# Second layer's projections: 512 weight columns as moving operand for query-key and value chunks, one PSUM bank per token block, and the first two weight units split by row tile

**Profile.** How to read it: one execution, slowest core, us unless ns; L and a number is a source line. 1 busy time by engine, 2 the same in 40 slices (tenths; PEclk the granted TensorE clock), 3 DMA queues, 4 the chain that set the end, 5 groups by cost and what they waited for, 6 DMA issues and landing times.

```text
span 1334.4 us, 16873 instructions
## 1 busy us (share of the span) xinstructions
PE 1187.6 (89%) x6472; PEld 866.7 (65%) x6472; DVE 729.4 (55%) x1447; ACT 576.7 (43%) x1269; POOL 836.8 (63%) x509
## 2 busy tenths in 40 slices
PE   7999999988987878878778778778999999999999
PEld 7998999974433323333333333334999999999998
DVE  5834035379767585766758576546788713311111
ACT  7386555443323232234222232234676465544442
POOL 7596568865654554454545545541887658788885
PEclk9899999998999998899989999999999999999999
DMA  8433445559999999999999999998643335455542
GB/s 256 158 127 127 151 149 202 194 196 402 425 426 427 424 427 425 425 426 426 426 425 426 425 426 427 426 426 315 219 158 127 127 127 190 159 190 188 190 158 95
DMA packets 138416, 381.86 MB, mean 286 GB/s; under 512 B 8544, under 2 KB 99680, under 8 KB 105568
## 3 DMA queue, kind: packets, MB, share of 16 engines
q0 software_dynamic: 36864, 268.45, 48.0%
q1 hardware_dynamic: 100000, 112.25, 25.4%
q10 hardware_dynamic: 1472, 0.09, 0.1%
HBM read 379.72 MB, written 1.05 MB: 285 GB/s over the span
## 4 chain that ended last, share of the span: by engine, by line
PE 57%; DMA 33%; DVE 3%; POOL 3%; ACT 2%; issue 1%; SPq 0%; ACTq 0%; DVEq 0%
PE ps L665 36%; DMA rows_w<-peer_rows_in,arena 32%; PE ps L903 9%; PE ps L1073 4%; PE ps L1026 2%; POOL rows_w L624 2%; DVE rows_w L2027 1%; PE ps L977 1%; DMA ring<-w_in_in 1%; ACT wgt L1371 1%; POOL w_lo L441 1%; PE ps L725 0%; ACT diag L1380 0%; PE ps L700 0%; PE ps L711 0%
## 5 line engine op out<-in xcount | busy, mean ns | idle before, releaser
L441 POOL TENSOR_TENSOR w_lo<-ring,w_hi 128x1024 fp32r<-128x1024 f32 x206 | 503.7, 2463 | 185.3 <-ACT w_hi L433 185.0
L903 PE MATMUL ps<-arena,diag 128*128 128x512 f32 x448 | 229.6, 664 | 94.3 <-ACT diag L1380 94.3
L433 ACT ACTIVATE w_hi<-ring 128x1024 fp32r<-128x1024 f32 x206 | 211.5, 1056 | 133.2 <-PE ps L665 98.6
L624 POOL DMA_INDIRECT arena<-peer_rows_in,arena x112 | 131.3, 1172 | 184.8 <-PE ps L903 171.7
L665 PE MATMUL ps<-hT_hi,w_hi 128*128 128x256 f32 x816 | 235.6, 289 | 3.9 <-POOL w_lo L441 3.9
L903 PEld LDWEIGHTS ps<-arena,diag 128*128 128x128 f32 x448 | 90.0, 209 | 228.8 <-ACT diag L1380 129.0
L665 PE MATMUL ps<-hT_hi,w_lo 128*128 128x256 f32 x816 | 232.7, 285 | 0.0
L665 PE MATMUL ps<-hT_lo,w_hi 128*128 128x256 f32 x816 | 232.7, 285 | 0.0
L903 PE MATMUL ps<-rows_w,diag 128*128 128x512 f32 x508 | 229.9, 600 | 2.4 <-ACT diag L1380 2.4
L2027 DVE CUSTOM_DVE_ANT_0 rows_w<-rows_w,arena 128x1024 f32<-128x1024 f32 x128 | 155.7, 1223 | 114.2 <-DMA rows_w<-peer_rows_in,arena 114.1
L624 POOL DMA_INDIRECT rows_w<-peer_rows_in,arena x128 | 162.4, 1269 | 71.1 <-PE ps L903 53.8
(11 more groups left out here) (400 smaller groups left out, 1751.8 us busy)
## 6 DMA issues: line engine op xcount, KB each, us to landing
ring<-w_in_in SPq DMA_DIRECT2D x45, 1024.0 KB, 5.1
ring<-w_ffn_gate_in SPq DMA_DIRECT2D x11, 1024.0 KB, 5.1
ring<-w_ffn_up_in SPq DMA_DIRECT2D x11, 1024.0 KB, 5.2
ring<-w_ffn_down_in SPq DMA_DIRECT2D x11, 1024.0 KB, 4.9
ring<-w_out_in SPq DMA_DIRECT2D x8, 1024.0 KB, 4.9
ring<-w_branch_attn_in SPq DMA_DIRECT2D x4, 1024.0 KB, 5.0
ring<-w_branch_mlstm_in SPq DMA_DIRECT2D x4, 1024.0 KB, 4.9
ring<-peer_w_query_in SPq DMA_DIRECT2D x4, 1024.0 KB, 4.9
```

The source lines that it names most:

```text
L433: act.activation(hi_of(n, u)[:, t, 0:cols], raw_half(n, g)[:, t, 0:cols], ACT.Copy).then_inc(sem("hi_ready"), 1)
L441: pool.tensor_tensor(lo_of(n, u)[:, t, 0:cols], raw_half(n, g)[:, t, 0:cols], hi_of(n, u)[:, t, 0:cols].bitcast(F32), ALU.subtract).then_i ...
L624: pool.indirect_dma_start(pick_row(k, 0, 2 * D), None, a["peer_rows"], bass.IndirectOffsetOnAxis(ap=idx[:, g // PH, j:j + 1], axis=0)).the ...
L903: ins = pe.matmul(acc[:, c, :], diag[:, p % 4, :], pick_row(p % TOPK, D + c * CW, CW), start=False, stop=True, skip_group_check=True)
```

**Timings so far.**

| what | value |
|---|---|
| time, median of 3 runs | 1337.56 us (1336.19 to 1338.99) |
| profiled execution: time, span | 1336.16 us, 1334.4 us |
| granted TensorE clock, mean | 0.967 |
| busy: PE, PEld | 1187.6 us (89%), 866.7 us (65%) |
| busy: DVE, ACT, POOL | 729.4 us (55%), 576.7 us (43%), 836.8 us (63%) |
| chain that ended last | PE 57%, DMA 33%, DVE 3%, POOL 3% |

**Computes.**

```python
def hybrid_layer(x, norm1_g, w_in, q_norm_g, k_norm_g, lb, hg_norm_g, w_branch, w_out,
                 norm2_g, w_gate, w_up, w_down):
    xn = rms_norm(x, norm1_g)
    proj = xn @ w_in
    q_sb, k_sb, v_sb, q_hg, f_hg, i_hg, g_hg, gate_sb, gate_hg = split_cols(proj, IN_SIZES)
    q = rms_norm(heads(q_sb), q_norm_g)
    k = rms_norm(heads(k_sb), k_norm_g)
    o_sb = stick_breaking_attention(q, k, heads(v_sb))
    o_hg = hgrn2_mixer(q_hg, f_hg, i_hg, g_hg, lb, hg_norm_g)
    y_sb = o_sb @ w_branch[:SB_WIDTH]
    y_hg = o_hg @ w_branch[SB_WIDTH:]
    mixed = jax.nn.sigmoid(gate_sb) * y_sb + jax.nn.sigmoid(gate_hg) * y_hg
    h = x + mixed @ w_out
    hn = rms_norm(h, norm2_g)
    return h + (jax.nn.silu(hn @ w_gate) * (hn @ w_up)) @ w_down
```

**Patch.** The halves of the `qk`, `v` and `hv` chunks are cut by rows instead of columns: four row tiles of all 512 columns, in units of two row tiles. A new function multiplies them, with 512 weight columns as moving operand and one bank for each token block, so that a chunk fills two banks over its two halves. ScalarE empties a bank per token block after the chunk, the first at a mark set when block 0 is done. The first two units of the second layer are split into upper and lower parts in two pieces each, one for every two row tiles here, and the first DMA piece is two row tiles of 512 columns. The transposed tokens go to other banks (`XBANK`); where only the index of a bank changes from `t // 2` to `XBANK[t // 2]` a further time, the diff is cut.

```diff
@@ -52,6 +52,7 @@
 NATT = len(ATT_GROUPS)
 PROBS = 8 * (P + 1)
 ABANK = (3, 0, 1, 2)
+XBANK = (6, 7, 3, 2)
 SBANK = (3, 1, 2, 0)
 SBW = SH * SD
 HGW = HH * HV
@@ -335,7 +336,12 @@
                 halves.append((len(chunks), g))
             chunks.append((name, views))
 
+        WIDE = ('qk', 'v', 'hv')
+
         def add_columns(name, w, c0):
+            if name in WIDE:
+                add_split(name, *[w[:, g * KU:(g + 1) * KU, c0:c0 + CW] for g in range(2)])
+                return
             add_split(name, *[w[:, :, c0 + g * HALF:c0 + (g + 1) * HALF] for g in range(2)])
 
         add_split("kv", w1[:, :, AK0:MQ0])
@@ -386,7 +392,7 @@
         down_half = [half for half in ffn_halves if chunks[half[0]][0] == "down"]
         ffn_unit = [unit[n, 0] for n in ffn_chunk]
 
-        FLAT = ("down", "branch_sb", "branch_hg")
+        FLAT = ("down", "branch_sb", "branch_hg") + WIDE
         early = unit[NPEER, 0] // 2 % 2
         ARENA_PICKS = (0, 1, 2, 3, 4, 5, 8)
         RING_ROWS = ((6, 7, 9, 10) if NQUERY % SLOTS == 0 else (9, 10, 6, 7)) + ((11, 14, 13, 15) if early == 0 else (14, 11, 15, 13))
@@ -428,15 +434,30 @@
                     act.wait_ge(slot_sem(n, g), loads[n, g])
                 if n == 0 and t.start == 0:
                     act.wait_ge(sem("gate_cols"), 16)
+                if n == NPEER and g == 0:
+                    for e in range(2):
+                        p2 = slice(t.start + 2 * e, t.start + 2 * e + 2)
+                        act.activation(hi_of(n, u)[:, p2, :], raw_half(n, g)[:, p2, :], ACT.Copy).then_inc(sem("hi_ready" if e else "first_hi"), 1)
+                    if first == 0:
+                        break
+                    continue
                 if u >= 4:
                     act.wait_ge(sem("unit_used"), u - 3)
                 act.activation(hi_of(n, u)[:, t, 0:cols], raw_half(n, g)[:, t, 0:cols], ACT.Copy).then_inc(sem("hi_ready"), 1)
-                if n == NPEER and g == 0 and first == 0:
-                    break
 
         def lower_parts(pool, n, g):
 
             for u, t, cols in split_units(n, g):
+                if n == NPEER and g == 0:
+                    for e in range(2):
+                        p2 = slice(t.start + 2 * e, t.start + 2 * e + 2)
+                        if e:
+                            pool.wait_ge(sem("hi_ready"), u + 1)
+                        else:
+                            pool.wait_ge(sem("first_hi"), t.start // KU + 1)
+                        pool.tensor_tensor(lo_of(n, u)[:, p2, :], raw_half(n, g)[:, p2, :], hi_of(n, u)[:, p2, :].bitcast(F32),
+                                           ALU.subtract).then_inc(sem("lo_ready" if e else "first_lo"), 1)
+                    continue
                 pool.wait_ge(sem("hi_ready"), u + 1)
                 pool.tensor_tensor(lo_of(n, u)[:, t, 0:cols], raw_half(n, g)[:, t, 0:cols], hi_of(n, u)[:, t, 0:cols].bitcast(F32),
                                    ALU.subtract).then_inc(sem("lo_ready"), 1)
@@ -511,8 +532,9 @@
                     else:
                         to = raw_half(n, g)[:, :, 0:v.shape[2]]
                     if n in (0, NPEER) and g == 0:
-                        sp.dma_start(to[:, 0:KU, :], v[:, 0:KU, :]).then_inc(sem(f"unit_loaded{n}"), 16)
-                        to, v = to[:, KU:KT, :], v[:, KU:KT, :]
+                        m = v.shape[1] // 2
+                        sp.dma_start(to[:, 0:m, :], v[:, 0:m, :]).then_inc(sem(f"unit_loaded{n}"), 16)
+                        to, v = to[:, m:, :], v[:, m:, :]
                         if n == NPEER:
                             sp.wait_ge(sem(f"row{TOPK - 1}"), 16 * NB * PH)
                     sp.dma_start(to, v).then_inc(slot_sem(n, g), 16)
@@ -664,6 +686,36 @@
                             for e, (still, moving) in enumerate(parts):
                                 ins = pe.matmul(to, still, moving, start=(t == 0 and (j == 0 or n == 0) and e == 0), stop=(t == KT - 1 and e == 2),
                                                 skip_group_check=True)
+                    ins.then_inc(sem("unit_used"), 1)
+
+            banks = [None, None]
+
+            def split_wide(n, g, evac, first, apart=0, plain=False, fresh=None):
+
+                for u, ts, _ in split_units(n, g):
+                    if n != NPEER or g:
+                        pe.wait_ge(sem("lo_ready"), u + 1)
+                    hi, lo = [w[:, u // 2 % 2].rearrange("p a c -> p (a c)").rearrange("p (t c) -> p t c", c=CW) for w in (w_hi, w_lo)]
+                    for j in range(2):
+                        js = slice(j * P, (j + 1) * P)
+                        if g == 0 and u % 2 == 0:
+                            banks[j] = begin_half(evac, first, apart)
+                        for i in (2 * (u % 2), 2 * (u % 2) + 1):
+                            t = g * KU + i
+                            if n == NPEER and g == 0 and j == 0:
+                                if i % 2:
+                                    pe.wait_ge(sem("lo_ready"), u + 1)
+                                else:
+                                    pe.wait_ge(sem("first_lo"), i // 2 + 1)
+                            if fresh is not None and j == 0 and t == 0:
+                                pe.wait_ge(sem("first_low"), 1)
+                            if fresh is not None and j:
+                                pe.wait_ge(sem("in_low"), fresh + max(t + 1, 2))
+                            x_h, x_l = (x3w_hi[:, t, :], x3w_lo[:, t, :]) if plain and j else (hT_hi[:, t, js], hT_lo[:, t, js])
+                            for e, (still, moving) in enumerate(((x_h, hi[:, i, :]), (x_h, lo[:, i, :]), (x_l, hi[:, i, :]))):
+                                ins = pe.matmul(banks[j], still, moving, start=(t == 0 and e == 0), stop=(t == KT - 1 and e == 2), skip_group_check=True)
+                        if j == 0 and t == KT - 1:
+                            ins.then_inc(sem("block_done"), 1)
                     ins.then_inc(sem("unit_used"), 1)
 
             pe.wait_ge(sem("ident_ready"), 1)
@@ -870,7 +922,7 @@
                 for t in range(KT):
                     if t % KU == 0:
                         pe.wait_ge(sem("r3_ready"), t // KU + 1)
-                    ins = pe.transpose(ps[:, t // 2, (t % 2) * S:(t % 2) * S + P], x3n[:, 0, t * P:(t + 1) * P], ident[:])
+                    ins = pe.transpose(ps[:, XBANK[t // 2], (t % 2) * S:(t % 2) * S + P], x3n[:, 0, t * P:(t + 1) * P], ident[:])
                     if t % 2:
                         ins.then_inc(sem("in_turned"), 1)
 
...
@@ -1003,8 +1055,10 @@
             for i, (n, g) in enumerate(halves2):
                 if i == 4:
                     pe.wait_ge(sem("in_low"), LOW_X3 + 2 * KT)
-                split_half(n, g, chunks[n][0] in ("qk", "v", "hv"), begin_half("p2_evac", f), fresh=None if i else LOW_X3,
-                           plain=chunks[n][0] == "qk")
+                if chunks[n][0] in WIDE:
+                    split_wide(n, g, "p2_evac", f, plain=chunks[n][0] == "qk", fresh=LOW_X3 if i < 2 else None)
+                else:
+                    split_half(n, g, False, begin_half("p2_evac", f))
                 for what, k in after2[i]:
                     do[what](k)
 
@@ -1124,6 +1178,17 @@
             act.wait_ge(sem("small_loaded"), NSMALL * 16)
 
             seen = [chunks[n][0] for n in range(N2)]
+
+            blocks = [0]
+
+            def wide_bank(n, b, apart):
+
+                if b == 0:
+                    blocks[0] += 1
+                    act.wait_ge(sem("block_done"), blocks[0])
+                else:
+                    act.wait_ge(sem("unit_used"), unit[n, 1] + 2)
+                return ps[:, (unit[n, 0] // 2 + b + apart) % LB, :]
 
             def leave1(n, g):
                 h = unit[n, g] // 2
...
@@ -1417,10 +1482,10 @@
                     gate_exp(g // PR + 1)
             act.wait_ge(sem("row_free"), PICKS - TOPK + XN_ROW + 2)
             upper_parts(act, NPEER, 0)
-            for t in range(KU):
+            for t in range(2):
                 upper_plain(t)
             upper_parts(act, NPEER, 0, 1)
-            for t in range(KU, KT):
+            for t in range(2, KT):
                 upper_plain(t)
             upper_parts(act, NPEER, 1)
             act.preload_act_table_set(LOG_EXP)
@@ -1437,20 +1502,19 @@
                 nm = chunks[n][0]
                 c = n - NPEER
                 h = 2 * c + g
+                if nm in WIDE:
+                    for b in range(NB if g else 0):
+                        to = qk2[:, b, c * CW:(c + 1) * CW] if nm == "qk" else v2[:, b, :] if nm == "v" else hv[:, b, :]
+                        bank = wide_bank(n, b, -(unit[NPEER, 0] // 2))
+                        ins = act.activation(to, bank, ACT.Copy, scale=rr[:, 1:2]) if nm == "qk" and b else act.activation(to, bank, ACT.Copy)
+                        ins.then_inc(sem("p2_evac"), 1)
+                    return
                 act.wait_ge(sem("unit_used"), unit[n, g] + 2)
```

(22 more changed lines are left out.)

**Forecast.** The prediction took TensorE's matmuls to bound the kernel from the second layer's first projection on. Gains of 2.0 us (matmuls) and 0.2 (head), less 0.1 (VectorE's chain), made 2.1 us: 1335.4 us, range 1333.2 to 1337.8.

**After the run.** The kernel needs nearly the same time, 0.21% less.

The changed kernel takes 1334.63 us (median of 20 runs, 1332.31 to 1338.34) against 1337.49 us (20 runs) of the kernel before. The ratio is 0.9979, interval 0.9973 to 0.9985: faster by 2.0 to 3.6 us. The profiled execution has a span of 1332.5 us and a mean granted clock of 0.965. A piece of the first two weight units is one row tile of 512 columns in the changed kernel, as many elements as two row tiles of 256, and not two row tiles of 512.

The account below looks back on a forecast made before the run.

Parts of the forecast that it names:

- fewer, wider matmuls: Changed chunks of the second layer: 24 matmuls of 512 columns replace 48 of 256, 0.28 us a half, 2.0 us over seven.
- three banks, with a mark after block 0, release the next bank in time: Bank evacuations of the changed chunks, one per token block: the next bank should be free in time; no loss counted.
- strongest rival: ScalarE empties banks late behind its splits, about 1.2 us in each of four chunks; about 1340.4 us; slower by over 0.2%: 0.10.
- splitting the first two units only widens the gap ahead of the third: Second layer's head: TensorE starts 1.5 us earlier, but release needs an earlier second-half load; gain 0 to 0.5, likeliest 0.2 us.
- GpSimd's 2.94 us for the third unit: Head of the second layer: time for GpSimd to make the low parts before TensorE goes on at 936.41 us.
- VectorE's level chain, with 0.7 us of slack, would cost 0.1 us: After the value chunks: their 1.1 us gain runs into VectorE's last result, 0.7 us ahead of TensorE; 0.1 us taken off.
- The sum: Whole kernel: 2.0 us from matmuls plus 0.2 at the head less 0.1 for VectorE's chain, 2.1 us or 0.16% faster.
- the class that was called likeliest, within 0.2%: Whole kernel's time within 0.2% of the kernel before: chance 0.57, against 0.33 for faster and 0.10 for slower.

**Why the prediction was right, and where it was wrong.**

**The main cause: fewer, wider matmuls.** The prediction said that a half of the changed chunks falls from 48 matmuls of 256 columns to 24 of 512, that this saves 0.28 us a half because only the cost per matmul is halved, and that seven of eight halves lie on the path, 2.0 us. That is the main cause of the measured 2.9 us (1337.49 to 1334.63, interval 2.0 to 3.6). With each wide matmul issued as two narrow ones and all else kept, the kernel took 1336.57 us, ratio 0.9996 to the kernel before (0.9985 to 1.0006). The changed kernel took 1334.67 us on the same chip. In the trace the four value halves with what lies between them take 38.28 us before, 37.23 changed, 38.29 cut in two: 0.26 us a half. The first three halves on the path save 35.69 - 34.78 = 0.91 us once a wait in them is taken away. Together 1.96 us of 2.0 expected, but of that only 1.4 arrive. The cost per matmul here is that of a matmul with the load of its stationary operand: both were halved in number together (48 of each in a narrow half, 24 in a wide one), and the runs don't part them.

The Trainium skill, page "TensorE: Matmul & The Clock Gate", section "Back-to-back issue gap", gives the gap of an isolated matmul at the full clock as columns over 2.4 GHz plus about 2.5 ns. By this rule a half would save an estimated 0.06 us (48 x 109.2 ns less 24 x 215.8 ns), 0.4 us in seven halves. The direction agrees, the size doesn't: the trace of the kernel before has 5.75 us / 48 = 119.8 ns and 5.47 us / 24 = 227.9 ns at a granted clock of 1.00 (2.4 GHz), and the measurement decides. The same section says that in a stream of weight loads and matmuls both set the spacing, and names a sustained 131 ns at 512 columns; the halves of 24 here took 5.45 to 5.49 us, 227 to 229 ns each.

**That three banks, with a mark after block 0, release the next bank in time: wrong, 0.5 us.** A changed chunk holds two of three banks until its end. The second chunk's block 1 needs the bank of the first chunk's block 0, and ScalarE empties it late: it stood 5.8 us waiting for VectorE's lower bounds, with the full bank behind that in its order. With ScalarE's exponential of these bounds put later, ScalarE emptied the bank at once and the stretch from the third weight unit to the end of the seventh half fell from 35.29 to 34.78 us. The time of that kernel, 1335.14 us, does not resolve it. The prediction named a late bank as its strongest rival, but with ScalarE's splits ahead of it and 1.2 us in each of four chunks. It happened in one chunk, and ahead of it stood a wait for VectorE.

**That splitting the first two units only widens the gap ahead of the third, which comes earlier only if its load lands earlier, about 0.2 us: the size about right in one profile, the reason wrong.** The third unit came 0.2 us earlier in one profile of the changed kernel and 0.6 in another. With the split put into the kernel before and nothing else, the unit came 0.6 us earlier (7.81 us after the last tokens' transposes, not 8.43 or 8.46), with the narrow loads as they were. With the wide layout but whole units it came at 8.43. So it is the split, not the load. The load did land earlier: ScalarE waited for the third unit's by 0.72, 0.38 and 0.32 us in the three profiles with narrow loads, and not at all in the five with wide ones, and the 8.43 us of the wide layout with whole units shows that this alone brought nothing. (The 0.2 us of the first profile of the changed kernel is what remained when ScalarE waited 0.37 us for the second unit's load.) The prediction read GpSimd's 2.94 us for the third unit as its work. The same subtraction took 2.35 to 2.42 us for each of the first two units: the rest is standing behind VectorE's sum of squares, which in turn stands behind GpSimd's second unit. In all eight profiles the third unit reached TensorE 2.28 to 2.32 us after the sum of squares ended, and that took 1.97 or 1.98 us with whole units and 1.22 to 1.26 with pieces, where GpSimd is done with the second unit 0.3 to 0.7 us sooner.

The Trainium skill, page "SBUF — State Buffer", section "SBUF: two separate sides", says that VectorE and GpSimd share a port pair as an exclusive lock, which an instruction of VectorE with two SBUF inputs takes against one of GpSimd that reads SBUF, and that the loser blocks fully. The trace agrees to within 0.2 us: in the second profile of the kernel before, 934.40, where GpSimd's second unit ends, plus 1.24 us for an undisturbed sum of squares is 935.64, measured 935.48; from there the undisturbed 2.42 us of a subtraction lead to 937.90, measured 937.75. No run here moved the sum of squares alone, so that each of the three stands behind the one before is read from their times and not shown by an experiment of its own.

**That VectorE's level chain, with 0.7 us of slack, would cost 0.1 us: nothing came off.** From the end of the twelfth half to the last matmul every kernel takes 320.86 or 320.87 us, however early it got there. VectorE moved along: the last operation of its chain started at 1048.15 us in the changed kernel where it had started at 1049.89, and TensorE took the result at 1049.65 where it had at 1051.54, with 0.6 us of slack left of 0.7.

**The sum.** Predicted: 2.0 + 0.2 - 0.1 = 2.1 us. By the two traces of the changed kernel: 0.2 or 0.6 at the head, 1.4 of the 2.0 from the matmuls (0.5 lost to the bank), 1.6 or 2.1 in all. That the second profile's 2.1 meets the sum is luck: 0.5 us lost at the bank, which the sum put at nothing, and 0.4 us more at the head than it had. The timed 2.9 us is higher, with an interval that ends at 2.0, and lies at the edge of the class that was called likeliest, within 0.2%: the ratio is 0.9979. The 0.8 us or more between the traces and the median have no cause that a run shows. The expert lookup ahead of the change ended anywhere in a range of 3.4 us in the profiles, so it may be chance; but the first piece of the changed load is issued while the lookup's last rows are on their way, and no run kept the wide matmuls with the old loads.

**What to carry to other kernels.**

Where the chain of waits is matmul after matmul, compare the time that a matmul of each width takes in the same trace: what the wider ones save on the same columns, times the halves on the path, is the gain, and here it was right to a few per cent before a wait took part of it away. Ask then who frees the banks: a layout that holds two of three banks to the end of a chunk makes every wait in the evacuating engine's order count. And an elementwise time of GpSimd next to a busy VectorE is not its work alone; look at what VectorE does in those microseconds before you put a delay down to a load.

**What the runs showed of the hardware.**

- A matmul with the load of its 128x128 stationary operand took 119.8 ns at 256 moving columns and 227.9 at 512. That is 108.1 ns for 256 more columns and, as an estimate from these two widths, a fixed 11.7 ns for each. The loads came once per matmul also where two in a row used the same stationary operand.
- GpSimd's subtraction of 128x1024 elements took 2.35 to 2.42 us, and 3.30 when VectorE's sum of squares of 128x1024 was under way; the sum took 1.98 us instead of 1.24 when GpSimd had begun before it.
- The stretch of 321 us after the twelfth half repeats within 0.01 us over eight profiles, while the end of the expert lookup varies by 3.4 us, more than the whole effect. Eleven or twelve runs gave the ratio to about 0.1%, 1.3 us; two traces compared by stretches show tenths of a us.
